# A float32 transformer layer on one core: activation parts staged three pairs ahead, the last up block evacuated behind the splits, thirteen Strassen pairs for twelve

**Profiler page.** How to read it: one execution, slowest core, us unless ns; L and a number is a source line. 1 busy time by engine, 2 the same in 40 slices (tenths; PEclk the granted TensorE clock), 3 DMA queues, 4 the chain that set the end, 5 groups by cost and what they waited for, 6 DMA issues and landing times.

```text
span 1742.5 us, 25685 instructions
## 1 busy us (share of the span) xinstructions
PE 1732.3 (99%) x8706; PEld 1470.0 (84%) x8706; DVE 1184.1 (68%) x1618; ACT 956.1 (55%) x1271; POOL 9.9 (1%) x22
## 2 busy tenths in 40 slices
PE   9999999999999999999999999999999999999999
PEld 7888888888788888888888888888888888888887
DVE  6788876667755455545565667777777666788777
ACT  7765656666754444444664565555555555555453
POOL 0000000000000000000000000000000000000000
PEclk9999999999999999999999999999999999999999
DMA  8555554476655555556855445555555555555654
GB/s 321 192 172 172 171 173 158 169 166 166 163 188 191 189 192 192 187 195 221 301 183 189 147 169 193 187 189 190 187 188 191 193 188 186 169 206 192 206 194 169
DMA packets 90960, 330.93 MB, mean 190 GB/s; under 512 B 10224, under 2 KB 10480, under 8 KB 89872
## 3 DMA queue, kind: packets, MB, share of 16 engines
q1 hardware_dynamic: 89424, 321.96, 54.7%
q0 software_dynamic: 1472, 8.12, 2.8%
HBM read 326.83 MB, written 2.10 MB: 189 GB/s over the span
## 4 chain that ended last, share of the span: by engine, by line
PE 93%; DVE 2%; DMA 2%; ACT 2%; issue 1%; SPq 0%; ACTq 0%; DVEq 0%
PE ps L381 22%; PE ps L362 13%; PE ps L364 13%; PE ps L363 13%; PE ps L384 11%; PE ps L756 4%; PE ps L758 4%; PE ps L757 4%; DMA w_raw<-in_stream 2%; PE ps L484 1%; PE ps L485 1%; PE ps L483 1%; PE ps L528 1%; PE ps L527 1%; ACT w_hi L843 1%
## 5 line engine op out<-in xcount | busy, mean ns | idle before, releaser
L1397 DVE TENSOR_TENSOR w_lo<-w_raw,w_hi 128x1024 fp32r<-128x1024 f32 x514 | 626.8, 1224 | 459.1 <-ACT w_hi L843 458.6
L843 ACT ACTIVATE w_hi<-w_raw 128x1024 fp32r<-128x1024 f32 x514 | 539.7, 1057 | 507.8 <-PE ps L364 309.7
L381 PE MATMUL ps<-u,w_hi 128*128 128x512 f32 x1664 | 580.8, 395 | 0.0
L384 PE MATMUL ps<-u,w_lo 128*128 128x256 f32 x1664 | 461.8, 278 | 0.0
L381 PEld LDWEIGHTS ps<-u,w_hi 128*128 128x128 f32 x1664 | 312.1, 188 | 72.4
L384 PEld LDWEIGHTS ps<-u,w_lo 128*128 128x128 f32 x1664 | 312.4, 188 | 0.2
L362 PE MATMUL ps<-w_hi,u 128*128 128x512 f32 x608 | 241.0, 396 | 0.6 <-DVE w_lo L1429 0.6
L364 PE MATMUL ps<-w_hi,u 128*128 128x512 f32 x608 | 237.4, 390 | 0.0
L363 PE MATMUL ps<-w_lo,u 128*128 128x512 f32 x608 | 237.0, 390 | 0.0
L362 PEld LDWEIGHTS ps<-w_hi,u 128*128 128x128 f32 x608 | 114.4, 188 | 24.6 <-issue 1.0
L364 PEld LDWEIGHTS ps<-w_hi,u 128*128 128x128 f32 x608 | 114.3, 188 | 24.2
(11 more groups left out here) (404 smaller groups left out, 2373.2 us busy)
## 6 DMA issues: line engine op xcount, KB each, us to landing
w_raw<-in_stream SPq DMA_DIRECT2D x600, 512.0 KB, 3.3
x_tok<-in_x SPq DMA_DIRECT2D x2, 1024.0 KB, 8.6
mem_raw<-in_mem_by_feature POOLq DMA_DIRECT2D x2, 1024.0 KB, 7.3
x_tok<-in_x POOLq DMA_DIRECT2D x2, 1024.0 KB, 7.6
mem_tok<-in_mem POOLq DMA_DIRECT2D x2, 1024.0 KB, 14.7
x_t<-in_x_t SPq DMA_DIRECT2D x7, 256.0 KB, 5.2
w_raw<-in_stream SPq DMA_DIRECT2D x4, 256.0 KB, 5.1
m_st<-ncm POOLq DMA_DIRECT2D x8, 128.0 KB, 9.4
```

What stands on the lines that cost most here:

```text
L381: pe.matmul(ps[:, bank + m, :], w_hi[:, s, lo:lo + P], act[:, kc, :, :].rearrange("p h t -> p (h t)"), start=(kc == 0), stop=False)
L384: mm = pe.matmul(ps[:, bank + m, T:2 * T], w_lo[:, s, lo:lo + P], act[:, kc, 0, :], start=False, stop=(kc == KC - 1))
L843: act.activation(w_hi[:, s, :], w_raw[:, s, :], ACT.Copy).then_inc(hi_made, 1)
L1397: TTo(w_lo[:, s, :], w_raw[:, s, :], w_hi[:, s, :].bitcast(F32), ALU.subtract).then_inc(lo_made, 1)
```

**Starting point.**

| | before |
|---|---|
| time, median of 3 runs | 1743.65 us (1742.89 to 1744.5) |
| the profiled execution's own time | 1744.25 us |
| its span | 1742.5 us |
| TensorE matmuls, busy | 1732.3 us, 99% of the span, 8706 instructions |
| VectorE, busy | 1184.1 us, 68% |
| ScalarE, busy | 956.1 us, 55% |
| matmuls waiting for the low parts of activations, 1380 us to the end | 2.7 us in 3 waits, the longest 2.0 us |

**Reference program.**

```python
def conv_glu_ffn(u, w_up, conv_ffn, b_conv_ffn, w_down):
    h = causal_dwconv(u @ w_up, conv_ffn) + b_conv_ffn
    return (jax.nn.silu(h[..., :D_FF]) * h[..., D_FF:]) @ w_down     # D_FF = 5632
...
    x = x + conv_glu_ffn(rms_norm(x, g_ffn), w_up, conv_ffn, b_conv_ffn, w_down)
```

**Patch.** The places of Strassen pairs become one list for each half, of six and seven, and with them the order of the pairs. `stage` runs three places ahead instead of two and stands before the pair's split; place 2 is staged inside the up projection. `up_first` (ScalarE), `up_scale`, `up_tap` and `up_gate` (VectorE), which stood between single splits, now stand behind whole ones. One more form of activation sums is made during the up projection. The products, their three terms and the buffers of the weight sums stay.

```diff
 QN = FC // 2
-FAST_AT = (4, 7, 10, 13, 16, 19)
-_fast = [2 * i for i in range(1, len(FAST_AT) + 1)]
-_plain = [q for q in range(QN) if q not in _fast]
-ORDER = [_fast.pop(0) if p in FAST_AT else _plain.pop(0) for p in range(QN)]
+FAST_AT = ((3, 6, 9, 12, 15, 18), (3, 6, 8, 11, 14, 16, 19))
+FORMS = max(len(at) for at in FAST_AT)
+
+
+def _order(at):
+    fast = [2 * i for i in range(1, len(at) + 1)]
+    plain = [q for q in range(QN) if q not in fast]
+    return [fast.pop(0) if p in at else plain.pop(0) for p in range(QN)]
+
+
+ORDER = [_order(at) for at in FAST_AT]
+FAST = [(j, p, ORDER[j][p] // 2 - 1) for j in range(2) for p in FAST_AT[j]]
 G_END = G_DOWN + FC * 2
...
             [("h_hi_c", [P, 8, 2, T], F32R), ("u_lo", [P, 4, BLK], F32R), ("dpad3", [P, 512], F32),
-             ("h_hi_a", [P, 2, 2, T], F32R), ("dpad4", [P, 512 + 4096], F32), ("n_lo_a", [P, 4, BLK], F32R)])
+             ("h_hi_a", [P, 3, 2, T], F32R), ("dpad4", [P, 4096], F32), ("n_lo_a", [P, 4, BLK], F32R)])
         (x0_t, x0_tok, lat_tok, kpx, zi8, zf8, g8a, g8b, v_aug, qk, kpe, ncm, cos_g, sin_g, gq, gk, gp, q_tok,
...
-        def h_high(p, k):
-            home, first = (h_hi_a, 0) if p < 2 else (h_hi_b, 2) if p < 14 else (h_hi_c, 14)
-            return home[:, p - first, k, :]
-
-        def h_high_pair(p):
-            home, first = (h_hi_a, 0) if p < 2 else (h_hi_b, 2) if p < 14 else (h_hi_c, 14)
+        def h_high(q):
+            p = ORDER[0].index(q)
+            home, first = (h_hi_a, 0) if p < 3 else (h_hi_b, 3) if p < 15 else (h_hi_c, 15)
             return home[:, p - first, :, :]
-        def h_pair(tensor, p):
-            return tensor[:, 2 * ORDER[p]:2 * ORDER[p] + 2, :]
+        def h_pair(tensor, q):
+            return tensor[:, 2 * q:2 * q + 2, :]
...
                         for n in range(2):
-                            mm = down_products((g + k) % SLOTS, p, k, t, n, 4 * j + 2 * t + n, first=(p == 0 and k == 0),
-                                               last=(j == 0 and p == QN - 1 and k == 1))
+                            mm = down_products((g + k) % SLOTS, ORDER[j][p], k, t, n, 4 * j + 2 * t + n,
+                                               first=(p == 0 and k == 0), last=(j == 0 and p == QN - 1 and k == 1))
                     mm.then_inc(w_used, 1)
             def down_fast(j, p):
-                g, i = G_DOWN + 2 * (QN * j + p), FAST_AT.index(p)
+                g, q = G_DOWN + 2 * (QN * j + p), ORDER[j][p]
+                i, done = q // 2 - 1, [(a, b) for a, b, c in FAST].index((j, p))
                 s0, s1 = g % SLOTS, (g + 1) % SLOTS
-                begin, end = i == 0, i == len(FAST_AT) - 1
+                begin, end = p == FAST_AT[j][0], p == FAST_AT[j][-1]
                 c11, c12, c21 = (ps[:, 4 * j + b, :] for b in range(3))
                 e1, e5, e6, e7 = (ps[:, 4 * (1 - j) + b, :] for b in range(4))
                 early, late = slice(0, P), slice(P, T)
-                k1, k2 = 2 * ORDER[p], 2 * ORDER[p] + 1
+                k1, k2 = 2 * q, 2 * q + 1
                 left, right = slice(0, BLK), slice(BLK, 2 * BLK)
...
                 pe.wait_ge(lo_made, g + 2)
-                three(e1, h_high(p, 0)[:, early], h_lo[:, k1, early], *weights(s0, right), begin, end).then_inc(w_used, 1)
-                three(c11, h_high(p, 1)[:, early], h_lo[:, k2, early], *weights(s1, left), False, False)
+                three(e1, h_high(q)[:, 0, early], h_lo[:, k1, early], *weights(s0, right), begin, end).then_inc(w_used, 1)
+                three(c11, h_high(q)[:, 1, early], h_lo[:, k2, early], *weights(s1, left), False, False)
                 pe.wait_ge(sem("n_low"), i + 1)
                 three(c12, *form(N3), *weights(s1, right), False, False).then_inc(w_used, 1)
-                pe.wait_ge(sem("u_low"), 2 * (len(FAST_AT) * j + i) + 2)
+                pe.wait_ge(sem("u_low"), 2 * done + 2)
                 three(e5, *form(N5), *sums(0), begin, end)
                 three(e7, *form(N7), *sums(1), begin, end)
                 three(e6, *form(N6), *sums(2), begin, end)
-                three(c21, h_high(p, 1)[:, late], h_lo[:, k2, late], *sums(3), False, False).then_inc(sem("fast_done"), 1)
+                three(c21, h_high(q)[:, 1, late], h_lo[:, k2, late], *sums(3), False, False).then_inc(sem("fast_done"), 1)
             for j in range(2):
                 for p in range(QN):
                     if j == 0:
                         if p == 0:
                             pe.wait_ge(sem("up_sum"), 2 * UP_ITER - 1)
-                        if p == FAST_AT[0]:
+                        if p == FAST_AT[0][0]:
                             pe.wait_ge(sem("up_sum"), 2 * UP_ITER)
                         pe.wait_ge(sem("h_low"), p + 1)
                     elif p == 0:
                         pe.wait_ge(sem("extras_read"), 5)
-                    elif p == FAST_AT[0]:
+                    elif p == FAST_AT[1][0]:
                         pe.wait_ge(sem("half_made"), 1)
-                    if p in FAST_AT:
+                    if p in FAST_AT[j]:
                         down_fast(j, p)
...
             def stage(p):
-                act.activation(h_high_pair(p), h_pair(h_ff, p), ACT.Copy).then_inc(sem("h_high"), 1)
+                q = ORDER[0][p]
+                act.wait_ge(sem("h_made"), q // 2 + 1 if p < 15 else UP_ITER)
+                act.activation(h_high(q), h_pair(h_ff, q), ACT.Copy).then_inc(sem("h_high"), 1)
             up_pass(Pos(G_UP), 0, True)
             up_pass(Pos(G_UP + UP_PER), 1, False)
-            act.wait_ge(sem("h_made"), 1)
             stage(0)
             stage(1)
             i_home = 0
             with act.Fori(0, 4) as j:
                 up_pass(Pos(G_UP + 2 * UP_PER, j, UP_PER), j + 2, False, j)
             i_home = 1
-            with act.Fori(0, len(FAST_AT) - 4) as j:
+            with act.Fori(0, FORMS - 4) as j:
                 up_pass(Pos(G_UP + 6 * UP_PER, j, UP_PER), j + 6, False, j + 4)
-            with act.Fori(0, UP_ITER - 2 - len(FAST_AT)) as j:
-                up_pass(Pos(G_UP + (2 + len(FAST_AT)) * UP_PER, j, UP_PER), j + 2 + len(FAST_AT), False)
+            stage(2)
+            with act.Fori(0, UP_ITER - 2 - FORMS) as j:
+                up_pass(Pos(G_UP + (2 + FORMS) * UP_PER, j, UP_PER), j + 2 + FORMS, False)
             def down_split(n):
-                g, p = G_DOWN + 2 * n, n % QN
+                g, j, p = G_DOWN + 2 * n, n // QN, n % QN
                 s = g % SLOTS
-                if p not in FAST_AT:
+                if p not in FAST_AT[j]:
                     for k in range(2):
                         act.wait_ge(landed[s + k], Pos(g + k).landed(0))
                         act.wait_ge(w_used, g + k - SLOTS + 1)
                         act.activation(w_hi[:, s + k, :], w_raw[:, s + k, :], ACT.Copy).then_inc(hi_made, 1)
-                        if n == 2 and k == 0:
-                            up_first(UP_ITER - 1, 1, xb, ub)
                     return
-                i = len(FAST_AT) * (n // QN) + FAST_AT.index(p)
+                i = [(a, b) for a, b, c in FAST].index((j, p))
                 if i:
...
                     up_low(UP_ITER - 1, 1, xb)
+                if n + 3 < QN:
+                    act.wait_ge(w_used, G_DOWN)
+                    stage(n + 3)
                 if n + 2 < 2 * QN:
                     down_split(n + 2)
-                if n + 2 < QN:
-                    act.wait_ge(w_used, G_DOWN)
-                    act.wait_ge(sem("h_made"), ORDER[n + 2] // 2 + 1 if n + 2 < 14 else UP_ITER)
-                    stage(n + 2)
-                if n % QN == FAST_AT[-1] + 1:
-                    act.wait_ge(sem("fast_done"), len(FAST_AT) * (n // QN + 1))
+                if n == 0:
+                    up_first(UP_ITER - 1, 1, xb, ub)
+                if n % QN == FAST_AT[n // QN][-1] + 1:
+                    act.wait_ge(sem("fast_done"), len(FAST_AT[0]) if n < QN else len(FAST))
                     act.activation(u_sum[:, 0, :], ps[:, 4 * (1 - n // QN), :], ACT.Copy).then_inc(sem("extras_read"), 1)
...
             i_home = 1
-            with dve.Fori(0, len(FAST_AT) - 4) as j:
+            with dve.Fori(0, FORMS - 4) as j:
                 up_pass(Pos(G_UP + 6 * UP_PER, j, UP_PER), j + 6, False, j + 4)
-            with dve.Fori(0, UP_ITER - 2 - len(FAST_AT)) as j:
-                up_pass(Pos(G_UP + (2 + len(FAST_AT)) * UP_PER, j, UP_PER), j + 2 + len(FAST_AT), False)
-
-            def up_end(c):
-                if c == 0:
-                    up_scale(UP_ITER - 1, 1, xb)
-                if c in (1, 2):
-                    up_tap(2 - c, UP_ITER - 1, 1, xb, ub)
-                if c == 3:
-                    up_gate(UP_ITER - 1)
+            stage(2)
+            with dve.Fori(0, UP_ITER - 2 - FORMS) as j:
+                up_pass(Pos(G_UP + (2 + FORMS) * UP_PER, j, UP_PER), j + 2 + FORMS, False)
             def down_split(n):
-                g, p = G_DOWN + 2 * n, n % QN
```

(34 more changed lines are left out.)

**Estimate beforehand.** The prediction took TensorE to set the down projection's end, one matmul every 0.23 us, except where it waits for VectorE. Its terms, -0.7 - 0.4 + 1.1 + 0.8 + 3.8 + 1.7 = +6.3, gave about 1750.0 us, range 1744.5 to 1753.0.

**Effect.** Change in run time: +0.38%.

| | before | after |
|---|---|---|
| time, median of 6 runs | 1743.43 us (1742.0 to 1744.5) | 1750.31 us (1748.68 to 1750.72) |
| ratio to before, 95% interval | | 1.0038 [1.0025, 1.0051] |
| the profiled execution's own time, its span | 1744.25 us, 1742.5 us | 1750.2 us, 1748.4 us |
| matmuls, instructions | 8706 | 8703 |
| matmul waits in the down projection | 2.7 us in 3 waits | 9.6 us in 5 waits |

The page's first part hides the change: TensorE is busy for 99% of the span in both kernels, and even shorter in sum. Here it is for the changed kernel.

A forecast was written before the change was run, and what follows sets the result against it.

The forecast's parts named there:

- Three matmuls fewer: Down projection: the thirteenth Strassen pair, with 21 matmuls instead of 24, saves 3 x 0.227 = 0.7 us.
- The wait for activations in the middle of half 0: Staging ahead of the splits removes the late 0.4 us wait for activations at 1591 us.
- The start: Start of the down projection: TensorE's loss moves to the first Strassen pair instead of vanishing, about 5.3 us, +1.1.
- 4.2 us for before: TensorE's loss at the old stage start: 1.95 us gap, some 1.7 us lower clock, 0.35 us before the first Strassen pair.
- Place 3 of half 1: In half 1, place 3's weight sums stand behind the 2.28 us addition of the first half: +0.8 us.
- The close pairs: Places 6, 8 and 14, 16: one plain pair's 5.4 us hides the 7.0 us only in part, +3.8 us.
- The clock after them: A lowered clock after the close pairs' gaps, up to 1.7 us each; 1.7 us counted for both.
- the reason for the close pairs: Each close pair's sums wait for the end of the Strassen pair before, buffers being single: about 1.9 us gap, twice.

**Why the prediction was right in time, and where its reasons were not.**

**The main cause.** The kernel became 6.9 us slower (1743.43 to 1750.31 us), mainly because seven Strassen pairs in half 1, the second half of the output columns, put them only two places apart twice (6 and 8, 14 and 16), and TensorE stands still for 1.99 and 2.52 us ahead of the second of each: 4.5 of the 5.9 us by which the two traced executions differ. With half 1 at places three apart and twelve pairs the kernel took 1745.67 us, ratio to before 1.0007 [0.9998, 1.0017] where the changed kernel had 1.0038 [1.0025, 1.0051], and both gaps were gone.

**The sum, term by term**, from the two traces. Three matmuls fewer: -0.7 us, as predicted. The wait for activations in the middle of half 0: gone, -0.6 us (predicted -0.4). The start: +1.0 us (predicted 1.1); against matmuls one step of 0.227 us apart, TensorE was 4.4 us behind at the first Strassen pair before, and 5.4 us behind at the second one after. (The prediction's 4.2 us for before is more than its own three parts, 1.95, 1.7 and 0.35 us, which make 4.0.) Place 3 of half 1, behind the addition of the first half: a gap of 0.96 us (predicted 0.8). The close pairs: 4.5 us of gaps (predicted 3.8). The clock after them: nothing in the profiled execution (predicted 1.7). The end: +0.8 us, not predicted. Together 6.0 us, where the spans differ by 5.9; the prediction's sum was 6.3 us, and its time 1750.0 us. That the two agree so well is partly luck: the 1.7 us of clock that were not there stand against 0.7 us more of gaps and 0.8 us at the end.

The two waits before that these terms start from, beside the first one (1.95 us idle ahead of the matmul at 1515.01 us), are the first Strassen pair's and the one in the middle of half 0:

```profile
1528.17 0.47 PE L756 MATMUL ps<-w_hi,h_hi_b 128*128 128x512 f32 x1 [0.35 <-DVE h_lo L1998]
...
1591.59 0.50 PE L756 MATMUL ps<-w_hi,h_hi_c 128*128 128x512 f32 x1 [0.42 <-DVE h_lo L1998]
```

**The start was read rightly.** The prediction said that the gap ahead of the matmuls that wait for activations would move to the first Strassen pair, since its weight sums stand behind activations that ScalarE makes only after the conv. The sums began at 1514.37 us where it had 1514.5, TensorE went on at 1521.52 us where it had 1521.5. With the new staging alone, all Strassen pairs at their old places, the kernel took 1744.32 us, ratio 1.0006 [0.9996, 1.0015], with one gap of 4.38 us: the staging gives nothing by itself, as the splits, the convolution and the first sums still go through VectorE and ScalarE one after another.

**The step that failed: the reason for the close pairs.** The prediction had their sums wait for the end of the Strassen pair before, "the buffers being single". That wait is there, but it is not alone. The raw weights of a pair go into the slots of the pair two places before, and these come free with its low parts; two places apart, that is the end of the other Strassen pair's 7.0 us sequence. From there a transfer of 1 MB took 5.2 us, and it ended close to the other wait, 0.36 us before it for place 8 and 0.65 us behind it for place 16. A second set of sum buffers took only 1.0 us of the 4.5 us away (1749.72 us), freeing the raw slots 1.5 and 0.5 us earlier only 0.5 us (1749.95 us), both together 3.0 us (1745.88 us). The size of the wait that the prediction named was right: with the slots freed early and the sum buffers single, both gaps were 1.99 us, and it had 1.9. What it left out is that the sums do not hide once this wait is gone.

On such repeated gaps, the Trainium skill's Perfetto Trace Analysis, section Optimization Strategy, says that they can mean too few buffers for the next tile. The trace agrees, with a caution from these runs: two kinds of buffer were short by nearly the same time, 1.0 and 0.5 us for either alone against 3.0 us for both.

**The step on the clock was mis-sized.** The prediction expected up to 1.7 us of lowered clock after each gap like that of 1.95 us idle before, and counted 1.7 us for both. In the profiled execution of the changed kernel the granted clock stayed at 1.00 after all five gaps. The loss is not a constant of the gap: with the raw slots freed earlier, in an execution of 1753.77 us where the median was 1749.95, gaps of the same 1.99 us came with a clock of 0.91 over the 20 us around each. That is about 1.8 us for each gap (an estimate, 0.09 of 20 us), about the most that the prediction allowed.

```profile
1660.00:1680.00 20.00, 18.17 (x73) 14.51 (x73) 13.54 (x13) 7.76 (x8) 0.00 (x0) 0.91 0.57 200
...
1700.00:1720.00 20.00, 18.17 (x73) 14.54 (x73) 14.98 (x14) 9.69 (x10) 0.00 (x0) 0.91 0.50 161
```

The Trainium skill's TensorE: Matmul & The Clock Gate, section What's actually happening, says of the matmuls at a kernel's start that the number of them at the lower clock varies from run to run. These traces show the like behind a gap: a gap of 1.99 us had none after it in the changed kernel, and matmuls 0.43 us apart instead of 0.23 with the slots freed earlier.

**What it did not see: the end.** The sums that join the Strassen accumulators ended 1.7 us ahead of the last matmul instead of 3.1, so that the last four stores came in a bunch, and the span ended 4.8 us after the start of the last matmul instead of 4.0 us. The trace of the kernel with half 1 three apart has 4.0 us again (1741.08 to 1745.1).

**Left open**: why the same gap is followed by the lower clock in one execution and not in another, and what thirteen Strassen pairs would take at a wider spacing. With the second set of sum buffers and the earlier slots together, gaps of 0.86 and 0.66 us remain; there the sums start 0.08 us behind the last landing of the transfer, so the refill of the raw slots holds them still.

**What to carry to other kernels.**

Before putting expensive tiles closer together, count for each the longest chain from one to the next through every buffer it takes from the other, raw input slots too, against the main engine's work between them: here 5.2 us of transfer and 7.0 us of preparation against 10.2 us of matmuls. Where two such waits end together, an experiment that frees one can show little (here 1.0 and 0.5 us), and only the pair of edits shows the cause (3.0 us). Making a part earlier gains nothing if the next thing on the same engine then waits for another engine; follow the order of both engines to the instruction that the main engine needs.

**What was not expected of the hardware.**

The same gap did not always cost the same clock, and where it did, most of the cost came back. Ahead of the first Strassen pair of half 0, at place 3, stands a gap of 3.26 us in the five kernels that have this place. The full clock followed it at once in the changed kernel (1.00 over the ten microseconds from 1520 us), with the raw slots freed earlier and with both edits; with the second set of sum buffers alone and with half 1 three apart, 13 matmuls 0.43 us apart followed it. For half 1 three apart the same ten microseconds had 0.66 in the mean:

```profile
1520.00:1530.00 10.00, 9.09 (x28) 7.24 (x29) 9.89 (x16) 4.48 (x6) 0.00 (x0) 0.66 0.56 179
```

Yet that execution had no gap ahead of place 6, where the changed kernel's had 1.68 us: VectorE sets when that pair is ready, and a slower TensorE only waits less. Of some 2.6 us that 13 such matmuls lose (an estimate, 13 x 0.2 us), 0.7 us were left: from the down projection's first matmul to place 6's first product with weight sums it took 40.2 us, and 39.5 us in the changed kernel.
